# A conditioned hybrid decoder layer on eight cores: gate rows from one-column matmuls and a diagonal

## What was changed

The gate vectors are made like the others: 16 one-column matmuls for each step, and DVE adds the bias column into `gtc` (L1563's form). DVE then writes two blocks of a matrix `diag` [128, 1024]: block x is the identity times the column x, times 0.5, in bf16. A new step `grow` (two for each gate, half 0 and half 1) multiplies a 128x128 matrix of ones by 512 columns of `diag` into bank 7, which puts the value of each channel on every partition; ACT copies the bank into `gtrows`. `crep`, `brow`, their DVE work and loads, and the input `b_ada` go. For j = 2 the scaling of the down blocks moves behind the block j = 2 of the unit (`late_gates`), for j = 5 and 8 the two steps stand in the lane with 1.5 us of planned delay ahead of each. What waited for the gate's `mcol` now waits for the copy.

```diff
     def mod(j, c4):
-        P.put("mod", j, c4, us=(8 * 256 / 2400.0 + 256 / 2400.0) if j % 3 == 2 else 16 * 0.027)
+        P.put("mod", j, c4, us=16 * 0.027)
+
+    def grow_task(j):
+        for half in range(2):
+            yield 1.5
+            P.put("grow", j, half, us=MM)
 
     def mod_task(j):
-        if j % 3 == 2:
-            P.load("brow", "brow", j)
         for c4 in range(4):
...
+        if j % 3 == 2:
+            yield from grow_task(j)
+            yield 1.0
...
                     gates()
                     load(1, 0)
                     load(1, 1)
-                    gu(u, range(2, u.nj))
+                    gu(u, range(2, 3))
+                    late_gates()
+                    gu(u, range(3, u.nj))
...
     def gates():
         for c4 in range(4):
             mod(2, c4)
-        run_all(scale_task(0, 0, 4))
+        grown.append(P.spawn("grow", grow_task(2)))
...
+    def late_gates():
+        P.finish(grown[0])
+        run_all(scale_task(0, 0, 4))
...
 (TensorE)
                         pe.wait_ge(S["mcol"], n - 1)
-                    if j % 3 == 2:
+                        if j % 3 == 0 and c4 == 0:
+                            pe.wait_ge(S["gcopy"], at["grow", j - 1, 1])
+                    for kc in range(2):
                         for k in range(KC):
-                            mm(pss[pb][:, 0:256], crep[:, k, :], w[:, k, :], k == 0, False)
-                        if c4 == 0:
-                            pe.wait_ge(DS["brow"], at["brow", j])
-                        mm(pss[pb][:, 0:256], ones_bf[0:1, :], brow[:, c4 * 256:(c4 + 1) * 256], False, True).then_inc(S["mod"], 1)
+                            t = mm(pss[pb][:, kc:kc + 1], w[:, k, kc * 128:(kc + 1) * 128], cactb[:, k:k + 1], k == 0, k == KC - 1)
+                    t.then_inc(S["mod"], 1)
+                elif kind == "grow":
+                    j, half = key
+                    pe.wait_ge(S["diag"], 4 * n)
+                    if half == 0:
+                        pe.wait_ge(S["mcol"], at["mod", j, 3])
                     else:
...
+                        pe.wait_ge(S["gcopy"], n - 1)
+                    mm(pss[7][:], ones_bf[:], diag[:, half * 512:(half + 1) * 512], True, True).then_inc(S["grow"], 1)
...
 (ScalarE)
+                elif kind == "grow":
+                    j, half = key
+                    act.wait_ge(S["grow"], n)
+                    act.activation(out=gtrows[:, j // 3, half * 512:(half + 1) * 512], in_=pss[7][:], func=AF.Copy).then_inc(S["gcopy"], 1)
...
 (VectorE)
-                    dve.wait_ge(S["memset"], 5)
-                    for k in range(KC):
-                        ts(out=crep[:, k, :], in0=ones_bf[:], scalar1=cact[:, k:k + 1], scalar2=None, op0=ALU.mult).then_inc(S["crep"], 1)
...
                     if role == 2:
-                        ts(out=gtrows[:, li, c4 * 256:(c4 + 1) * 256], in0=pss[pb][:, 0:256], scalar1=0.5, scalar2=None,
-                           op0=ALU.mult).then_inc(S["mcol"], 1)
+                        if c4 == 0 and li:
+                            dve.wait_ge(S["grow"], 2 * li)
+                        tt(out=gtc[:, c:c + 2], in0=pss[pb][:, 0:2], in1=bcol[:, j * KC + c:j * KC + c + 2], op=ALU.add).then_inc(S["mcol"], 1)
+                        dve.wait_ge(S["mcol"], n)
+                        for x in (c, c + 1):
+                            ts(out=diag[:, x * 128:(x + 1) * 128], in0=ident[:], scalar1=gtc[:, x:x + 1], scalar2=0.5, op0=ALU.mult,
+                               op1=ALU.mult).then_inc(S["diag"], 1)
...
                     dve.wait_ge(DS["wd%d%d" % (u.s, j)], at["wd", run, p, j])
-                    dve.wait_ge(S["mcol"], at["mod", 8 if run == 2 else 2, 3])
+                    dve.wait_ge(S["gcopy"], at["grow", 8 if run == 2 else 2, 1])
...
 (GpSimd)
-                elif kind == "brow":
-                    j, = key
-                    if j > 2:
-                        pool.wait_ge(S["mod"], at["mod", j - 3, 3])
-                    pool.dma_start(out=brow, in_=bada_d[j * D:(j + 1) * D].rearrange("(o n) -> o n", o=1)).then_inc(DS[n], 16)
```

More of the change, by code:

```diff
@@ L285, in down, with channel_mixer @@
                 P.put("store", 4 * u.tg + t)
-    def channel_mixer(units, pre, post, head=None, gates=None, late=None, last=None, store=False):
+    def channel_mixer(units, pre, post, head=None, gates=None, late_gates=None, late=None, last=None, store=False):
         ups, downs = {}, {}
@@ L390, in order_of_work @@
     P.load("blk2", "blk2", 2)
-    P.load("brow", "brow", 2)
     run_all(load_d(0, 0, 1, 4, False))
     n1 = {tg: P.spawn("n1", norm_pe(("h1", tg)), 6.5 if tg == 1 else 0.0) for tg in G.first_tgs[1:]}
-    h2, o1, o2, mods = {}, {}, {}, {}
+    h2, o1, o2, mods, grown = {}, {}, {}, {}, []
     def gates():
@@ L457, in post @@
                 ring_load()
-    channel_mixer([u for u in G.units if u.run < 2], pre, post, None, gates, last=lambda: P.put("log_table"))
+    channel_mixer([u for u in G.units if u.run < 2], pre, post, None, gates, late_gates, last=lambda: P.put("log_table"))
     P.put("qkn")
@@ L664, in late2 @@
         load(1, 1)
-    channel_mixer([u for u in G.units if u.run == 2], pre2, lambda u: None, head3, None, late2, store=True)
+    channel_mixer([u for u in G.units if u.run == 2], pre2, lambda u: None, head3, None, None, late2, store=True)
     P.drain()
@@ L680, in build_nc @@
     wada_d = din("w_ada", [D, 9 * D])
-    bada_d = din("b_ada", [9 * D])
     gcol_d = din("gcols", [128, 3 * KC])
@@ L717, in build_nc @@
     bcol = sb("bcol_s", [128, 9 * KC], F32)
-    crep = sb("crep", [128, KC, 128], BF16)
+    diag = sb("diag", [128, D], BF16)
+    gtc = sb("gtc", [128, KC], F32)
     ssb = sb("ssb", [128, 5 * 20], F32)
@@ L726, in build_nc @@
     psb = [p[:].bitcast(BF16) for p in pss]
-    names = ["memset", "cact", "cactb", "crep", "sumsq", "root_a", "root", "row", "rowa", "tr0", "trf", "trmoda", "trmodv",
+    names = ["memset", "cact", "cactb", "diag", "grow", "gcopy", "sumsq", "root_a", "root", "row", "rowa", "tr0", "trf", "trmoda", "trmodv",
              "mod", "mtmp", "mcol", "hmod", "gate", "silu", "up", "hid", "down", "xadd", "scale", "qkn", "projv", "projqk",
@@ L1128, in tensor @@
                         if c4 == 0:
-                            pe.wait_ge(S["crep"], KC)
                             pe.wait_ge(DS["blk2"], 16)
@@ L1137, in tensor @@
                         pe.wait_ge(S["mcol"], n - 1)
-                    if j % 3 == 2:
+                        if j % 3 == 0 and c4 == 0:
+                            pe.wait_ge(S["gcopy"], at["grow", j - 1, 1])
+                    for kc in range(2):
                         for k in range(KC):
-                            mm(pss[pb][:, 0:256], crep[:, k, :], w[:, k, :], k == 0, False)
-                        if c4 == 0:
-                            pe.wait_ge(DS["brow"], at["brow", j])
-                        mm(pss[pb][:, 0:256], ones_bf[0:1, :], brow[:, c4 * 256:(c4 + 1) * 256], False, True).then_inc(S["mod"], 1)
-                    else:
-                        for kc in range(2):
-                            for k in range(KC):
-                                t = mm(pss[pb][:, kc:kc + 1], w[:, k, kc * 128:(kc + 1) * 128], cactb[:, k:k + 1], k == 0, k == KC - 1)
-                        t.then_inc(S["mod"], 1)
+                            t = mm(pss[pb][:, kc:kc + 1], w[:, k, kc * 128:(kc + 1) * 128], cactb[:, k:k + 1], k == 0, k == KC - 1)
[5 more added lines that the diff above has]
+                        pe.wait_ge(S["mcol"], at["mod", j, 3])
+                    else:
+                        pe.wait_ge(S["gcopy"], n - 1)
+                    mm(pss[7][:], ones_bf[:], diag[:, half * 512:(half + 1) * 512], True, True).then_inc(S["grow"], 1)
                 elif kind == "gate":
@@ L1261, in tensor @@
                             pe.wait_ge(S["mcol"], total["mod"])
+                            pe.wait_ge(S["gcopy"], total["grow"])
                     pe.wait_ge(S["masked"], n)
@@ L1791, in vector @@
                         dve.wait_ge(DS["wout"], 16)
-                        dve.wait_ge(S["mcol"], at["mod", 5, 3])
+                        dve.wait_ge(S["gcopy"], at["grow", 5, 1])
                     tt(out=wout[:, k, :], in0=wout[:, k, :], in1=gtrows[:, 1, :], op=ALU.mult).then_inc(S["scale_out"], 1)
@@ L2166, in _host_inputs @@
     shared = {
-        "w_ada": sq("w_ada"), "b_ada": sq("b_ada"),
+        "w_ada": sq("w_ada"),
         "gcols": np.ascontiguousarray(np.concatenate([col(sq("norm_ffn1")), col(sq("norm_mix")), col(sq("norm_ffn2"))], axis=1)),
```

1 line of the change is left out of this document (removed).

## What the kernel has to compute

```
c_act = silu(c)
mod = c_act @ w_ada + b_ada                       # (B, 9 * 1024)
sh1, sc1, gt1, sh2, sc2, gt2, sh3, sc3, gt3 = split(mod, 9)
h = modulate(rms_norm(x, norm_ffn1), sh1, sc1)
x = x + 0.5 * gt1 * swiglu(h, ffn1_w_gate, ffn1_w_up, ffn1_w_down)
h = modulate(rms_norm(x, norm_mix), sh2, sc2)
x = x + gt2 * hybrid_mixer(h, ...)                # attention + convolution
h = modulate(rms_norm(x, norm_ffn2), sh3, sc3)
x = x + 0.5 * gt3 * swiglu(h, ffn2_w_gate, ffn2_w_up, ffn2_w_down)
```

## Baseline

| | us |
|---|---|
| time, median of 3 runs | 2241.93 (2241.0 to 2243.52) |
| span of the slowest core (3) in the profiled execution | 2236.9 |
| spans of the other cores | 2197.9 to 2233.6 |
| PE busy on core 3 | 2145.4 (96%) |
| DVE, ACT, POOL busy on core 3 | 1041.5, 588.7, 497.4 |

### Its profile

One profiled execution on the slowest core, in us unless ns is written; L12 is line 12 of the kernel. 1 busy time (PEld: TensorE's weight loads), 2 busy tenths in 40 slices (PEclk: granted clock), 3 DMA queues, 4 the chain that ended last, 5 costly groups with the idle time before them and its releaser, 6 DMA issues.

```text
span 2236.9 us, 34137 instructions; the slowest of 8 cores (2197.9 to 2236.9 us)
## 1 busy us (share of the span) xinstructions
PE 2145.4 (96%) x11340; PEld 1032.7 (46%) x11340; DVE 1041.5 (47%) x1849; ACT 588.7 (26%) x1039; POOL 497.4 (22%) x607
## 2 busy tenths in 40 slices
PE   1899999999999999999999999899999999999999
PEld 1344444444444444444555555444444544444444
DVE  1254444436644454454545454666433444454443
ACT  2511111123311101136777775211121211111110
POOL 2211210014311122034635645310001212010100
PEclk9999999999999999999999999999999999999999
DMA  9843651208653466087442545741311445052302
GB/s 145 182 60 45 91 80 20 38 14 223 146 76 46 59 95 132 1 185 105 58 51 35 61 48 76 114 51 15 76 38 19 116 69 73 4 74 39 57 36 106
DMA packets 251681, 165.54 MB, mean 74 GB/s; under 512 B 168432, under 2 KB 232048, under 8 KB 249584
## 3 DMA queue, kind: packets, MB, share of 16 engines
q0 software_dynamic: 146832, 127.95, 36.0%
q1 hardware_dynamic: 104672, 35.31, 8.0%
HBM read 207.93 MB, written 19.92 MB: 102 GB/s over the span
## 4 chain that ended last, share of the span: by engine, by line
PE 87%; DMA 4%; issue 2%; DVE 2%; POOL 2%; ACT 1%; SPq 1%; another core or an unknown queue 0%; POOLq 0%; ACTq 0%; DVEq 0%
PE ps L1070 87%; DMA Dw<-ffn_w_gate 2%; DMA B<-B 2%; SPq L2077 1%; ACT C L1438 1%; POOL C L2005 1%; DVE B L1589 0%; DMA C<-C 0%; POOL rstd L2000 0%; SPq L2075 0%; PE ps L1112 0%; DMA B<-C 0%; DVE A L1600 0%; DVE C L1772 0%; ACT Dw L1479 0%
## 5 line engine op out<-in xcount | busy, mean ns | idle before, releaser
L1070 PE MATMUL ps<-B,Dw 128*128 128x512 bf16 (+2 forms) x6144 | 1319.2, 371 | 17.4 <-DMA Dw<-ffn_w_gate 5.6
L1070 PEld LDWEIGHTS ps<-B,Dw 128*128 128x128 bf16 x6144 | 596.5, 98 | 665.7 <-issue 43.3
L1070 PE MATMUL ps<-Dw,E 128*128 128x512 bf16 x1960 | 445.3, 381 | 9.8 <-DVE E L1595 6.3
L1460 ACT ACTIVATE E<-ps 128x512 f32<-128x512 f32 (+1 forms) x264 | 152.7, 578 | 1145.9 <-PE ps L1070 1139.1
L1595 DVE TENSOR_TENSOR E<-ps,E 128x512 bf16<-128x512 f32 (+1 forms) x256 | 171.1, 668 | 601.2 <-PE ps L1070 585.8
L1600 DVE TENSOR_TENSOR A<-ps,A 128x512 f32<-128x512 f32 x552 | 372.7, 689 | 80.7 <-PE ps L1070 79.1
L1070 PEld LDWEIGHTS ps<-Dw,E 128*128 128x128 bf16 x1960 | 188.7, 98 | 251.4 <-issue 36.8
L1913 POOL DMA_DIRECT2D Dw<-ffn_w_gate x60 | 42.5, 708 | 468.6 <-PE ps L1070 468.6
L1070 PE MATMUL ps<-B,C 128*128 128x512 bf16 (+1 forms) x512 | 114.1, 366 | 1.7 <-DVE Dw L1799 1.7
L1625 DVE CAST Dw<-ps 128x480 bf16<-128x480 f32 (+2 forms) x88 | 47.4, 554 | 117.0 <-PE ps L1070 117.0
L1952 POOL DMA_DIRECT2D Dw<-w_in x60 | 54.2, 912 | 161.9 <-PE ps L1070 156.9
(11 more groups left out here) (118 smaller groups left out, 1322.6 us busy)
## 6 DMA issues: line engine op xcount, KB each, us to landing
Dw<-w_in POOLq DMA_DIRECT2D x60, 256.0 KB, 6.5
Dw<-ffn_w_down POOLq DMA_DIRECT2D x58, 256.0 KB, 5.8
Dw<-ffn_w_gate POOLq DMA_DIRECT2D x48, 256.0 KB, 5.0
Dw<-ffn_w_up POOLq DMA_DIRECT2D x48, 256.0 KB, 4.9
C<-w_ada POOLq DMA_DIRECT2D x24, 512.0 KB, 7.5
out<-A SPq DMA_DIRECT2D x15, 512.0 KB, 2.6
A<-xh POOLq DMA_DIRECT2D x3, 2048.0 KB, 48.3
A<-xo POOLq DMA_DIRECT2D x3, 2048.0 KB, 9.7
```

Of the source, the lines that this page charges most:

```text
L1070: return pe.matmul(out, lhsT=lhsT, rhs=rhs, start=first, stop=final)
L1460: act.activation(out=sgb[b][:, 0:w], in_=pss[b][:, 0:w], func=AF.Silu).then_inc(S["silu"], 1)
```

## Expected

The prediction took PE to bound the kernel where gate rows are made. Gains of 0.9 (j = 2) and 5.4 (j = 5 and 8) less 0.3 lost gave 6.0 us: 2241.93 to 2235.9 us, range 2232.8 to 2241.0.

## Measured

Change in run time: -0.35%.

The changed kernel measured 2233.63 us (median of 5 runs, 2232.11 to 2241.04) against 2242.47 for the kernel before in the same rounds: 8.8 us less, ratio 0.9965 with a 95% interval of 0.995 to 0.998. That is faster by more than the 0.2% the prediction set. The forecast was 2235.9, 6.0 us less. Executions in which one die ran clearly slower at a lower clock are left out of every ratio, and of every mean over six cores that goes by all executions, but not out of the medians.

A forecast was written before the change was run, and what follows sets the result against it.

The forecast's parts named there:

- PE is full, what leaves its queue leaves the end: Where gate rows are made, each us leaving PE's queue leaves the end; each new us of waiting returns in full.
- A new step is 0.41 us, not the 1.3 that 81 ns would give: Gate step of 16 one-column matmuls: 0.41 us by the trace, against an estimated 1.3 at the skill page's 81 ns.
- j = 5 and 8: 2.69 us each: Gates in the lane: 4.75 - 1.63 - 0.43 = 2.69 us gained each, 5.4 together, the copy's wait costed at nothing.
- j = 2: 0.9: First gate, with nothing between its steps: down steps start 0.9 us earlier, bounds 2.7 and -1.5.
- the wait for the scalings: At j = 2, the first down step waits 0.1 us for DVE's four scalings, otherwise hidden behind block 3.
- Other places, 0.3 lost: Places where DVE is slower or lane steps slide: 0.3 us lost, between 1 gained and 1.5 lost.
- The table: Rival: ACT's copy needs a table load, costing 2.6 us at j = 2; 2238.5 us, chance 0.05.
- The transposes' spacing: Rival: one-column groups with diagonals run at 56 ns, 0.90 us a step; 2240.8 us, chance 0.04.
- The clock: Rival: one-column groups count as idle, clock halves at j = 2, 5 and 8, 17 us; 2253 us, chance 0.05.
- The handover: Rival: at j = 2 scalings end late or the clock falls once, losing the 0.9 and more; 2238.5 us, chance 0.2.
- PE's number of wait places between 600 and 870 us unchanged: Sign that the forecast holds: PE still waits four times there, 1.4 us in all before the change.
- Given back at the start of run 1: Rival: the 0.9 us of j = 2 is lost where PE waits for normed rows anyway; 2237 us, chance 0.04.

The follow-up runs named there:

- place_only: The kernel before with only the change's estimated planner costs and delays, matmuls, copies and loads as they were; ratio 1.0001 to the kernel before.
- only_lane: The changed kernel with j = 2 made as before, j = 5 and 8 the new way; 2233.05 us, ratio 0.9956 to the kernel before.
- before_again: The kernel before, unchanged, measured against itself; ratio 0.9996.
- Samples two and three: The changed kernel repeated unchanged against the kernel before: 2234.16 us, ratio 0.9968, and 2253.44 us, ratio 0.9984.

## Looking back

### Why the prediction was right, and where its terms missed

- *PE is full, what leaves its queue leaves the end.* Held. 24 more groups in the lane cost 9.6 us in D and E, 0.40 us each, and removing the old steps took 4.9 us there.
- *A new step is 0.41 us, not the 1.3 that 81 ns would give.* Held in every row. The prediction took 81 ns, which the Trainium skill, TensorE: Matmul & The Clock Gate, section Back-to-back issue gap, gives for 128 columns, as if it held for a step of one-column matmuls. The table of that section has a floor of about 25 ns for 1 to 64 columns, and the 25.0 ns measured here, with a weight load each time, agree with it. So the 1.3 us was no estimate for this step, and what the prediction called a disagreement with the trace was its own choice of row.
- *j = 5 and 8: 2.69 us each.* 4.9 us for both instead of 5.4, D and E together. The missing 0.4 us is placement: the stretch in which two steps of j = 8 had been half free. The prediction named the stretch but took leaving it for a relief. It costs, since PE's own work there was free. place_only shows 0.5 us for it alone.
- *j = 2: 0.9.* 1.0. Steps, handover and scalings came within 0.2 us each; the wait for the scalings, taken at 0.1 us, was 0.
- *Other places, 0.3 lost.* B grew by 0.4 us (only_lane, which keeps the old j = 2, does not have it). Steps of j = 3 and 4 moved along with j = 2, and PE waits in B for DVE's additions five times, 1.6 us, where it waited four times, 1.4 us (core 1); that the rest comes from the moved steps too is argued, not shown. F is 0.6 us longer (598.6 on the mean of the 18 cores of the changed kernel's three profiles, against 598.0 for before, before_again and place_only), which is less than its scatter can settle. So the stages that repeat sum to 1.0 + 3.8 + 1.1 - 0.4 = 5.5 us, or 4.9 if F's 0.6 is real, where 6.0 was forecast. The term that was mis-sized is j = 5 and 8, 4.9 us where 5.4 was taken; the other places lost 0.4 to 1.0 where 0.3 was taken.
- *The time.* The first sample gained 8.8 us, of which the stages give 4.9 to 5.5. Some 3.3 to 3.9 us of it are not the change's steps, and that the measured time lies 2.3 us below the forecast, near the lower end of the range, is luck. Samples two and three bring the mean to 6.2 us. That this is so near the 6.0 forecast is in part luck as well: what part of the 0.7 to 1.3 us above the stages is real is not settled.
- *The rivals.* The table did not load. The transposes' spacing did not come. The clock did not fall, but it was the right thing to fear: twice the groups are enough on two cores of six. The handover lost nothing. *PE's number of wait places between 600 and 870 us unchanged* missed slightly: three for four, with the same total. "Given back at the start of run 1" can't be seen: C scatters by 12 us.

**Open.** Whether the change alters the waits in C and G. G is 69.1 to 70.0 on cores 1 and 5 and 69.4 to 79.1 on the others, whatever the kernel; in the profile of the changed kernel core 2 waits there once for 4.2 us, and core 1 not at all:

```profile
PE ps L1080 <- DVE E L1614: 4.2, 1, 4.2
```

DVE's product was itself late, and the timeline of core 2 shows for what:

```profile
1809.57 2.02 DVE L1608 TENSOR_SCALAR B<-B,cols 128x512 bf16<-128x512 bf16 x6 [7.32 <-DMA B<-B]
...
1811.51 0.69 DVE L1614 TENSOR_TENSOR E<-ps,E 128x512 bf16<-128x512 f32 x1
...
1812.55 3.77 PE L1080 MATMUL ps<-Dw,E 128*128 128x512 bf16 x10 [4.20 <-DVE E L1614]
```

DVE stood 7.3 us for one of SP's transposing DMAs, scaled what it brought, and only then came to the product. On cores 2, 3, 6 and 7 the mean of G is 75.9 us over the three kernels with all gates in the old way (before, before_again, place_only) and 72.8 over the three profiles of the changed kernel, 12 values each; on the mean of six cores that would be 2.0 us, about the remainder. But only_lane has 78.0 there and no smaller gain, so that the change shortens this wait is not shown. No kernel here was made for it.

### What to carry to other kernels

To get a vector onto partitions, let the matrix be the stationary operand and move one column: here 16 matmuls and 16 weight loads took 0.41 us where nine matmuls of 256 columns took 1.19. To have it as a row on all partitions costs two matmuls of a diagonal, 0.43 us for 1024 numbers, and a copy behind each, which another step has to cover. Short groups were cheap between dense work; with 128 in a row the clock fell on two cores of six, with 256 on all six. Taking work from the bottleneck pays in full only where the bottleneck has no waits of its own, so look at each place that a planner moves a step out of; and if several cores do the same work, measure an edit of 1 us by stages on all of them, not by the slowest core's time.

### What the runs showed that was not expected

- One-column matmuls cost 26.7 ns with the clock at 1.2 GHz and 25.0 at 2.4; only the dense ones behind them double.
- Two profiles of one kernel differed by 3.3 us in the mean of six like cores, and a core can wait 8 us in one profile at a place where it waits nothing in the next.
- The ratio of the same two kernels came out as 0.9965, 0.9968 and 0.9984 in three samples. Their intervals are 0.0023 to 0.0032 wide, and all of them hold 0.9975.
